# A three-pass float32 encoder: norm weight applied at eviction, two engines normalising, second-matrix weights split in pairs

**Profiler page.** One profiled execution on the slowest core, in us unless ns is written; L12 is line 12 of the kernel. 1 busy time (PEld: TensorE's weight loads), 2 busy tenths in 40 slices (PEclk: granted clock), 3 DMA queues, 4 the chain that ended last, 5 costly groups with the idle time before them and its releaser, 6 DMA issues.

```text
span 1090.2 us, 13525 instructions
## 1 busy us (share of the span) xinstructions
PE 1070.6 (98%) x5224; PEld 887.8 (81%) x5224; DVE 729.7 (67%) x1203; ACT 496.3 (46%) x809; POOL 83.0 (8%) x146
## 2 busy tenths in 40 slices
PE   9999998999999999999999999999999999999996
PEld 8888887988888888887787777779988888888884
DVE  5886787676576576578525656636675675675687
ACT  6132254563463463465424444425563463463453
POOL 3480000000000000000020000000000000000000
PEclk9999999999999999999999999999999999999998
DMA  7993234325325325310454323153235235235011
GB/s 237 392 373 100 78 96 155 113 58 180 112 60 176 114 61 174 114 40 4 143 144 164 109 92 105 60 229 99 78 78 193 78 77 193 78 78 193 1 39 78
DMA packets 33103, 134.76 MB, mean 124 GB/s; under 512 B 5328, under 2 KB 5456, under 8 KB 27280
## 3 DMA queue, kind: packets, MB, share of 16 engines
q0 software_dynamic: 12592, 64.65, 19.2%
q1 hardware_dynamic: 20448, 69.25, 18.8%
HBM read 115.37 MB, written 10.48 MB: 115 GB/s over the span
## 4 chain that ended last, share of the span: by engine, by line
PE 96%; DVE 3%; issue 1%; ACT 0%; DVEq 0%; POOL 0%; POOLq 0%; ACTq 0%
PE bank L448 30%; PE bank L449 30%; PE bank L450 30%; PE bank L601 2%; PE bank L583 1%; PE bank L568 1%; DVE xs L976 1%; PE bank L471 1%; DVE w_l L920 1%; PE bank L616 0%; DVE big L1015 0%; ACT w_h L723 0%; DVE a_l L1022 0%; ACT big L751 0%; DVE hx L925 0%
## 5 line engine op out<-in xcount | busy, mean ns | idle before, releaser
L448 PE MATMUL bank<-a_h,w_h 128*128 128x512 f32 (+1 forms) x896 | 338.2, 377 | 2.1 <-DVE a_l L1022 2.1
L450 PE MATMUL bank<-a_h,w_l 128*128 128x512 f32 (+1 forms) x896 | 335.9, 375 | 0.0
L449 PE MATMUL bank<-a_l,w_h 128*128 128x512 f32 (+1 forms) x896 | 335.8, 375 | 0.0
L448 PE MATMUL bank<-w_h,hx 128*128 128x512 f32 x568 | 221.8, 390 | 0.0
L450 PE MATMUL bank<-w_h,hx 128*128 128x512 f32 x568 | 221.0, 389 | 0.0
L449 PE MATMUL bank<-w_l,hx 128*128 128x512 f32 x568 | 221.0, 389 | 0.0
L723 ACT ACTIVATE w_h<-raw 128x1024 fp32r<-128x1024 f32 x115 | 121.2, 1057 | 180.6 <-PE bank L450 148.6
L920 DVE TENSOR_TENSOR w_l<-raw,w_h 128x1024 fp32r<-128x1024 f32 x115 | 139.5, 1220 | 94.8 <-PE bank L450 63.1
L448 PEld LDWEIGHTS bank<-a_h,w_h 128*128 128x128 f32 x896 | 169.5, 189 | 34.8 <-issue 5.5
L450 PEld LDWEIGHTS bank<-a_h,w_l 128*128 128x128 f32 x896 | 169.5, 189 | 30.4
L449 PEld LDWEIGHTS bank<-a_l,w_h 128*128 128x128 f32 x896 | 169.5, 189 | 29.5 <-issue 0.2
(11 more groups left out here) (111 smaller groups left out, 801.0 us busy)
## 6 DMA issues: line engine op xcount, KB each, us to landing
raw<-weights SPq DMA_DIRECT2D x116, 512.0 KB, 3.5
big<-blocks POOLq DMA_DIRECT2D x36, 1024.0 KB, 5.1
big<-big POOLq DMA_DIRECT2D x9, 1024.0 KB, 8.0
bias_tiles<-big POOLq DMA_DIRECT2D x8, 624.0 KB, 9.6
big<-bias_tiles POOLq DMA_DIRECT2D x8, 624.0 KB, 4.1
bias_tiles<-bias_rows POOLq DMA_DIRECT2D x48, 64.0 KB, 12.4
big<-x SPq DMA_DIRECT2D x8, 256.0 KB, 4.7
raw<-wave SPq DMA_DIRECT2D x8, 256.0 KB, 4.9
```

Of the source, the lines that this page charges most:

```text
L448: nc.tensor.matmul(dst, sh, mh, start=start, stop=False, skip_group_check=again)
L449: nc.tensor.matmul(dst, sh, ml, start=False, stop=False, skip_group_check=again)
L450: return nc.tensor.matmul(dst, sl, mh, start=False, stop=stop, skip_group_check=again)
```

**Timings so far.**

- time, median of 3: 1092.75 us
- profiled execution: time, span: 1091.99 us, 1090.2 us
- mean granted TensorE clock: 0.994
- TensorE (PE) busy: 1070.6 us, 98%
- VectorE (DVE) busy: 729.7 us, 67%
- ScalarE (ACT) busy: 496.3 us, 46%
- GpSimd (POOL) busy: 83.0 us, 8%
- chain that ended last, by engine: PE 96%, DVE 3%, issue 1%

**Task.**

```python
def rmsnorm(x, g):
    y = xf * lax.rsqrt(jnp.mean(xf * xf, axis=-1, keepdims=True) + NORM_EPS)
    return (y * g.astype(jnp.float32)).astype(x.dtype)
...
def sqrelu_mlp(h, w_up, w_down):
    a = jax.nn.relu(h @ w_up)
    return (a * a) @ w_down
...
    for i in range(DEPTH):
        h = rmsnorm(x, norm_mix[i])
        j = i // N_MIXERS
        if i % N_MIXERS == 0:
            x = x + short_conv_mixer(h, conv_w_in[j], conv_w[j], conv_w_out[j])
        else:
            x = x + neighborhood_attention_2d(h, attn_w_qkv[j], attn_rpb[j], attn_w_o[j])
        h = rmsnorm(x, norm_mlp[i])
        x = x + sqrelu_mlp(h, mlp_w_up[i], mlp_w_down[i])
    return rmsnorm(x, norm_final)
```

**Modification.** The norm weights of the three inner norms are no longer multiplied in when a tile is normalised; they lie along the partitions after the transposes, and are multiplied in there, by the scale of ScalarE's rounding and by a product in VectorE's subtraction, in eight pieces of 256 columns instead of four of 512. ScalarE normalises tiles 0 and 2, VectorE tiles 1 and 3. The order of work of both engines around the norms is another. The two units of a product of the second matrix are rounded by one instruction (`hi_pair`) and their residues made by one (`lo_pair`); the places of these in the lists differ from those of the single ones. The broadcast weight tile is loaded once, for the final norm.

```diff
+        def a_place(n, half):
+
+            return KT + 2 * KT * (n - 1) + KT * half
...
-                        pe.wait_ge(a_ready, ready + k // 2 + 1)
+                        pe.wait_ge(a_ready, ready + max(k + 1, 2))
...
-                    pe.wait_ge(xn_ready, 4 * (n - 1) + 2 * half + t + 1)
+                    pe.wait_ge(xn_odd if t else xn_even, 2 * (n - 1) + half + 1)
...
+            def hi_pair(tc, pos):
+
+                if pos > 6:
+                    return
+                w = second_first(tc) + 2 * pos
+                for u in range(2):
+                    _, there, count = source(w + u)
+                    act.wait_ge(there, count)
+                act.wait_ge(unit_done, w - 2)
+                both = Y_SOURCE[order_of(tc)[pos]].rearrange("p (s n) -> p s n", s=2)
+                nc.scalar.activation(wh_all[:, w % SLOTS:w % SLOTS + 2, :], both, ACT.Copy).then_inc(w_hi, 2)
...
+            def normalised(n, t):
+                act.wait_ge(rms_ready, 2 * (n - 1) + t // 2 + 1)
+                nc.scalar.activation(xn[t], xs[:, t, :], ACT.Copy, scale=nrm[:, 5, t:t + 1]).then_inc(xn_even, 1)
+
             def a_round(n, half):
-                for i in range(4):
-                    act.wait_ge(tr_done, 8 * (n - 1) + 4 * half + i + 1)
-                    nc.scalar.activation(a_h[:, 2 * i:2 * i + 2, 256 * half:256 * half + 256],
-                                         bank[norm_banks(n, half)[i]][:].rearrange("p (k t) -> p k t", k=2),
-                                         ACT.Copy).then_inc(a_hi, 1)
+
+                at = slice(256 * half, 256 * half + 256)
+                for k in range(KT):
+                    act.wait_ge(tr_done, 8 * (n - 1) + 4 * half + k // 2 + 1)
+                    src = bank[norm_banks(n, half)[k // 2]][:, 256 * (k % 2):256 * (k % 2) + 256]
+                    nc.scalar.activation(a_h[:, k, at], src, ACT.Copy, scale=gain(n, k)).then_inc(a_hi, 1)
 
             def second(tc):
-                first, order, n = second_first(tc), order_of(tc), {0: 1, CHUNKS: 2, 2 * CHUNKS: 4}.get(tc)
-                for pos in range(7):
-                    for u in range(2):
-                        if n is not None and pos == 6:
-                            continue
-                        hi(first + 2 * pos + u + 4)
-                        if (pos, u) == (0, 0):
-                            x_sums(tc, 3)
+                first, n = second_first(tc), {0: 1, CHUNKS: 2, 2 * CHUNKS: 4}.get(tc)
+                for pos in range(7 if n is None else 5):
+                    if pos == 0:
+                        x_sums(tc, 3)
+                    hi_pair(tc, pos + 2)
+                    if pos > 4:
+                        hi(first + 2 * pos + 4)
+                        hi(first + 2 * pos + 5)
                     if pos < 2:
                         x_rest(tc, pos + 4)
                     if pos == pos_of(tc, "P6"):
                         x_rest(tc, 6)
-                    if n is not None and pos == 4:
-                        act.wait_ge(sqa_zero, 1)
-                        act.wait_ge(adds, adds_after(tc, "P3"))
-                        squares(n, 0, None)
-                        squares(n, 1, None)
-                    if n is not None and pos == 5:
-                        root(n, 0)
-                        act.wait_ge(adds, adds_after(tc, "P7") - 2)
-                        squares(n, 2, 1)
-                        squares(n, 3, 1)
                 if n is None:
                     return
+                act.wait_ge(sqa_zero, 1)
+                act.wait_ge(adds, adds_after(tc, "P3"))
+                squares(n, 0, None)
+                squares(n, 1, None)
+                root(n, 0)
+                hi(first + 14)
+                if n < 4:
+                    normalised(n, 0)
+                hi(first + 15)
                 if n < 4:
                     a_round(n, 0)
+                act.wait_ge(adds, adds_after(tc, "P7") - 2)
+                squares(n, 2, 1)
+                squares(n, 3, 1)
+                hi(first + 16)
                 for t in range(2):
                     act.wait_ge(adds, adds_after(tc, "P7") + t + 1)
                     squares(n, 2 + t, 0)
...
                         root(n, 1 + t, slice(2 + t, 3 + t))
                 if n == 4:
                     return
-                hi(first + 16)
                 root(n, 1)
                 hi(first + 17)
+                normalised(n, 2)
...
-                        hi(w + 4)
+                        if m < 4:
+                            hi(w + 4)
+                        elif m % 2:
+                            hi_pair(tc, m // 2 - 2)
...
-            for i in range(4, 7):
-                hi(W_WO + i + 4)
+            normalised(3, 0)
+            hi(W_WO + 8)
+            hi(W_WO + 9)
             a_round(3, 0)
+            hi(W_WO + 10)
             hi(W_WO + 11)
             act.wait_ge(adds, ADDS_WO + 8)
             squares(3, 2, None)
             squares(3, 3, None)
             root(3, 1)
+            normalised(3, 2)
...
+            def lo_pair(tc, pos):
+
+                if pos > 6:
+                    return
+                w = second_first(tc) + 2 * pos
+                at = slice(w % SLOTS, w % SLOTS + 2)
+                both = Y_SOURCE[order_of(tc)[pos]].rearrange("p (s n) -> p s n", s=2)
+                dve.wait_ge(w_hi, w + 2)
+                nc.vector.tensor_tensor(wl_all[:, at, :], both, wh_all[:, at, :].bitcast(f32), ALU.subtract).then_inc(w_split, 2)
...
-            def inverse_rms(n, half, at=None):
+            def variance(n, half, at=None):
...
+            def inverse_rms(n, half, at=None):
+                at = at or slice(2 * half, 2 * half + 2)
                 dve.wait_ge(std_ready, 1 + 2 * (n - 1) + half + 1)
                 link(nc.vector.reciprocal(nrm[:, 3, at], nrm[:, 2, at]))
                 link(nc.vector.tensor_tensor(nrm[:, 4, at], nrm[:, 3, at], nrm[:, 3, at], ALU.mult))
                 link(nc.vector.scalar_tensor_tensor(out=nrm[:, 4, at], in0=nrm[:, 4, at], scalar=-0.5, in1=nrm[:, 1, at],
                                                     op0=ALU.mult, op1=ALU.mult))
-                link(nc.vector.scalar_tensor_tensor(out=nrm[:, 5, at], in0=nrm[:, 4, at], scalar=1.5, in1=nrm[:, 3, at],
-                                                    op0=ALU.add, op1=ALU.mult))
-
-            def normalised(n, t, signal):
-                dve.wait_ge(gb_in, 16 * n)
-                nc.vector.scalar_tensor_tensor(out=xn[t], in0=xs[:, t, :], scalar=nrm[:, 5, t:t + 1], in1=gb[:],
-                                               op0=ALU.mult, op1=ALU.mult).then_inc(signal, 1)
+                nc.vector.scalar_tensor_tensor(out=nrm[:, 5, at], in0=nrm[:, 4, at], scalar=1.5, in1=nrm[:, 3, at],
+                                               op0=ALU.add, op1=ALU.mult).then_inc(rms_ready, 1)
+                dve.wait_ge(rms_ready, 2 * (n - 1) + half + 1)
+
+            def normalised(n, t):
+                nc.vector.tensor_scalar(xn[t], xs[:, t, :], nrm[:, 5, t:t + 1], None, ALU.mult).then_inc(xn_odd, 1)
+
+            def result(t, f=slice(0, D)):
+                dve.wait_ge(gb_in, 16)
+                nc.vector.scalar_tensor_tensor(out=xn[t][:, f], in0=xs[:, t, f], scalar=nrm[:, 5, t:t + 1], in1=gb[:, f],
+                                               op0=ALU.mult, op1=ALU.mult).then_inc(out_ready, 1)
 
             def a_rest(n, half):
-                for i in range(4):
-                    dve.wait_ge(a_hi, KT * n + 4 * half + i + 1)
-                    at = slice(256 * half, 256 * half + 256)
-                    nc.vector.tensor_tensor(a_l[:, 2 * i:2 * i + 2, at],
-                                            bank[norm_banks(n, half)[i]][:].rearrange("p (k t) -> p k t", k=2),
-                                            a_h[:, 2 * i:2 * i + 2, at].bitcast(f32), ALU.subtract).then_inc(a_ready, 1)
+                at = slice(256 * half, 256 * half + 256)
+                for k in range(KT):
+                    dve.wait_ge(a_hi, a_place(n, half) + (k | 1) + 1)
+                    src = bank[norm_banks(n, half)[k // 2]][:, 256 * (k % 2):256 * (k % 2) + 256]
+                    nc.vector.scalar_tensor_tensor(out=a_l[:, k, at], in0=src, scalar=gain(n, k),
+                                                   in1=a_h[:, k, at].bitcast(f32), op0=ALU.mult,
+                                                   op1=ALU.subtract).then_inc(a_ready, 1)
 
             def second(tc):
-                first, order, n = second_first(tc), order_of(tc), {0: 1, CHUNKS: 2, 2 * CHUNKS: 4}.get(tc)
-                signal = out_ready if n == 4 else xn_ready
-                for pos in range(7):
-                    for u in range(2):
-                        if n is not None and pos == 6:
-                            continue
-                        if u == 1:
-                            evict(tc, pos)
-                        lo(first + 2 * pos + u + 3)
```

(94 more changed lines are left out.)

**Forecast.** The prediction took TensorE, busy 98% of the span, to bound the kernel: 1092.75 + 20 (P2 waits in eight chunks) + 1.5 (convolution) - 6.2 (norm waits) = 1108 us, 8 times in 10 between 1103 and 1112.

**Effect.** The kernel now needs 2.1% more time.

| | before | after |
|---|---|---|
| time, median | 1092.75 us (5 runs, 1091.03 to 1093.49) | 1116.02 us (5 runs, 1113.84 to 1116.69) |
| ratio | | 1.021, 95% interval 1.0196 to 1.0224 |
| span of the profiled execution | 1090.2 us | 1114.7 us |
| mean granted TensorE clock | 0.994 | 0.988 |
| TensorE busy | 1070.6 us, 98% | 1079.4 us, 97% |

The kernel became 2.1% slower. VectorE has 12 us less to do, and TensorE, whose instructions are the same 5224, is busy 9 us longer.

A forecast was written before the change was run, and what follows sets the result against it.

The forecast's parts named there:

- the wait that it named: Second-matrix stages: TensorE stands after P1 for P2's weights, 2.5 us in each of eight chunks, 1.5 us in the convolution's.
- P2's pair would be late: Second-matrix stages: split on VectorE behind the last up unit's sums, P2's pair ends at 320.1; TensorE needs it at 317.59.
- a wait of TensorE costs its own length: Whole kernel: TensorE is busy 98% of the span, so waits added or taken away count almost whole.
- The gain of the norms: Norms behind the first and fifth second-matrix stage: waits of 1.4 us and 4.8 us go, 6.2 us saved.
- the other pairs would just fit: Other second-matrix products: pairs need about 4.8 us of VectorE and ScalarE time, under the 5.44 us a product lasts.
- the third norm and the output tail count nothing: Third norm and output tail: the norm has no such wait and the tail keeps its order, so neither counts.

**Why the prediction was wrong.**

The change made two sorts of edits: around the norms it shared out and reordered the work, and in the second-matrix stages it rounded and split the weights of each product by one instruction for both of its units, in place of one for each. The forecast was 1108 us (1103 to 1112), 15 us slower; measured were 1116.02 us, 23 us slower than 1092.75. The direction was right, and so was the wait that it named. What it had no term for was the clock.

The main cause of the slowdown lies in the second-matrix stages. Each computes seven products one after the other, P1 and P2 first. In every stage the residues of P2's weights (the low parts, which VectorE makes by subtraction) come late: in eight of the nine stages TensorE has finished P1 and waits 2.45 us for them, in the ninth 1.4. VectorE makes them for both units at once, behind all the operand sums that follow the last unit of the first matrix; before, it made one unit's ahead of these sums. About 0.9 us of the delay come from ScalarE, which rounds two units instead of one before it squares what the sums wait for; in the ninth stage, that of the convolution, there is no square to be delayed. With P2's two units alone handled singly again, at their old places, and all other pairs kept, the kernel took 1083.97 us instead of 1116.02: this one pair costs 32 us. It costs them in two ways. With TensorE kept busy by useless matmuls during the wait the kernel took 1106.88 us, so 9.1 us are the clock and 22.9 us the standing.

Point by point:

- **That P2's pair would be late, and by how much: right.** The forecast had VectorE's pair end at 320.1 against a need at 317.59, 2.5 us of standing in each of eight stages, and 1.5 us in the convolution's: 21.5 us. In the trace after, in the same stage, the pair began at 319.54 and P2 followed 2.84 us behind P1's last matmul instead of 0.23. The two stages without a clock effect were 2.7 us longer. In the convolution's stage it was 1.66 us (41.51 us, and 39.85 with every weight split singly). That makes 23.3 us by the stages, and 22.9 by the times of the two runs above.
- **The step that failed: that a wait of TensorE costs its own length.** The forecast added and subtracted waits "almost whole" and had no term for the clock. At six of the eight waits the granted clock fell from 1.00 to 0.50 (2.4 to 1.2 GHz), between 0.4 us before and 1.3 us after TensorE resumed, and matmuls then started every 0.43 us instead of 0.23. In four of these stages this cost 1.6 us each (42.4 us, and 40.8 with the wait filled). In the two where the fall came while TensorE still stood it cost 1.4 us each. That is 9.3 us by the stages, and 9.1 by the times of the runs. The Trainium skill, page "TensorE: Matmul & The Clock Gate", section "Part 1: The HAM clock gate (the "warmup" mystery)", has these two levels and says "the default state is throttled, and activity releases the throttle". The trace agrees: the granted clock is at 0.50 or at 1.00 throughout, and with the wait filled it stayed at 1.00 in all eight stages.
- **The gain of the norms: right in kind, 8.7 us instead of 6.2.** With the norm part alone the kernel took 1084.03 us against 1092.77. The same term was missing here with the other sign: the kernel before had a slow stretch of its own, 0.50 from 184 to 186 us, behind its wait of 2.11 us, and the matmuls of the first matrix behind that wait took 48.11 us for 46.55. It could have been read from the profile of before: the clock is 1.00 through the whole wait and falls 1.4 us behind it. The rest, about 1 us, was not tested; TensorE resumes a little later than the length of a wait tells (in the changed kernel P2's first matmul started 2.61 us after its turn where the row says 2.45), and four waits went.
- **That the other pairs would just fit: right.** With all pairs but P2's the kernel took 1083.97 us, without any pair 1084.03. They were no gain either: they took 4.6 us off VectorE's busy time (719.9 us for 724.5), and none of this lay on the path.
- **That the third norm and the output tail count nothing: right.** From the start of the attention's output projection to the first second-matrix stage behind the third norm it took 97.97 us before and 97.87 after, and the last stage with the tail became longer by 2.7 us, the wait at P2 alone.

So of the 8 us by which the forecast was short, the missing clock is 9.1 and the standing 1.4, and the larger gain of the norms took 2.5 back. These terms are differences between the runs, so that they add up to 1116.05 (1092.75 + 22.9 + 9.1 - 8.7) proves little. It shows that the six other pairs add nothing. That the stages, measured one by one in the traces, give 23.3 and 9.3 us is the independent check.

Where P2's pair was moved ahead of the sums on VectorE the kernel took 1092.5 us: 23.5 us of the 32 come back by order. The other 8.5 stay, because the sums, and through ScalarE the next product's pair, become late in their place; a stage took 39.12 us where it took 38.08 without the pair. Both engines work through their lists strictly in order, as the page "TensorE: Matmul & The Clock Gate" of the Trainium skill says of ScalarE and VectorE, section "Architectural detail: the array is 16× 32×32, not 1× 128×128"; the trace shows it in ScalarE's rounding of the next product's pair in that run, which began at 316.57, though P1's last matmul had started at 314.42, behind two roundings that waited for sums.

What stays open: why two of the eight waits, of the same 2.44 us and in the same place of a stage, came with no fall of the clock, and why before the change a wait of 2.11 us was followed by one and a wait of 2.70 us was not. No run here told this apart. Nor was it separated which edit around the norms took their waits away, the tiles shared by two engines, the weights applied later, or the order. The 0.8 us that TensorE waited at 58 us in the changed kernel, ahead of all second-matrix stages, was 0.4 and 0.3 us in two of the other kernels and not there in three, the kernel before among them; it was not followed up.

**What to carry to other kernels.**

Merging two instructions into one makes the first half as late as the second. Before merging on an engine with an ordered list, look for the one place where the first half was needed early and other work stood between: one of seven places here, and it cost 32 us in a kernel where the other six gave nothing. Price a wait of TensorE by the clock as well, from the end of the wait on and for some us behind it: here the fall came between 0.4 us before and 1.4 us after work resumed. And if a short wait can't be removed, matmuls that compute nothing can be worth their place (9 us here).

**What the runs showed of the hardware.**

- A standing of TensorE of only 2.45 us, with matmuls back to back on both sides, was enough for the granted clock to fall to 0.50 in six of eight cases. A wait of 1.4 us in the convolution's stage did not do it, nor did waits of 0.3 us, nine of them in the kernel with P2's pair ahead of the sums. Filling 2.4 of the 2.8 us between two products with matmuls prevented it in all eight.
- The clock falls at the end of such a wait or behind it, and a look at the wait itself can miss it: it was 1.00 in the stretch 319.2 to 322.0, and 0.50 from 323 to 326, when TensorE was fully busy again. In two of the six cases it fell 0.4 us before TensorE resumed, in four 0.15 to 1.3 us after.
- VectorE normalised a tile of 128x1024 float32 with one value per partition as its only other operand in 0.75 us. The product before, which had the full-size norm weight as a further operand, took 2.48 us for two tiles, some 1.2 each, so the new one is about 1.65 times as fast. The Trainium skill, page "VectorE: DVE Perf Modes", section "Mode 2×_2P — use both read ports for one tensor", says that a float32 operation with a single tensor operand in SBUF runs at twice the rate. The rows go the same way, with less than the full factor for a whole instruction.
